# Key pages of the sample attention during layer 0's input GEMM, value pages one step per prompt unit

### What does this kernel compute?

```python
def _fox_sample(q, k_new, v_new, logf_new, k_pool, v_pool, lf_pool, page_table):
    b, l, h, d = q.shape
    past = page_table.shape[1] * k_pool.shape[1]
    k_all = jnp.concatenate([k_pool[page_table].reshape(b, past, h, d).astype(k_new.dtype), k_new], axis=1)
    v_all = jnp.concatenate([v_pool[page_table].reshape(b, past, h, d).astype(v_new.dtype), v_new], axis=1)
    lf_all = jnp.concatenate([lf_pool[page_table].reshape(b, past, h).astype(jnp.float32),
                              logf_new.astype(jnp.float32)], axis=1)
    c = jnp.cumsum(lf_all, axis=1).transpose(0, 2, 1)
    sc = jnp.einsum('bqhd,bkhd->bhqk', q, k_all).astype(jnp.float32) * (FOX_HD ** -0.5)
    sc = sc + c[:, :, past:, None] - c[:, :, None, :]
    ...
    p = jax.nn.softmax(sc, axis=-1).astype(v_all.dtype)
    return jnp.einsum('bhqk,bkhd->bqhd', p, v_all).reshape(b, l, h * d)
```

### What was edited?

- x is stored to a DRAM scratch before the GEMM's second pair. Its SBUF area then holds `kpage`, `qb`, `sc` and `s_nat`. During the attention, after value step 32, x is read back.
- The q of the sample rows is turned right after the q pairs of the GEMM, and stored, so that key steps can begin with the k and v pairs.
- 43 key steps stand on VectorE beside the k, v and u tiles, 8 beside the turned rows, 13 in the pooling mixer; none in the attention.
- The cached forget gates come with one indirect DMA of 128 rows (4 KB each), and are transposed by eight TensorE instructions inside the GEMM. Before, 128 DMAs of 4 KB fetched them.
- Suffix sums and sample softmax move to units 0 and 1. Value steps run one per unit from n = 2 on, through their own `vpage`.
- GpSimd makes the first two prompt masks after all its key multiplies.

```diff
-        x = sb("x", [P, DC, TOK])
+        x_area = ExitStack()
+        x = sb("x", [P, DC, TOK], F32, x_area)
+        x_area.close()
+        kpage = sb("kpage", [P, 4, 2, FW])
+        qb = sb("qb", [P, 2, FW])
+        sc = sb("sc", [P, DECB, FH, NPG + 1])
+        s_nat = sb("s_nat", [DECB, 4, FW])
...
+        vpage = sb("vpage", [P, 4, 2, FW], F32, xs_area)
+        s_own = sb("s_own", [FH, 2, FW], F32, xs_area)
...
+        def load_tile(sp, s, g, src):
+            sp.wait_ge(hi_ready, 2 * g - 1 + s)
+            sp.wait_ge(lo_ready, 2 * g - 1 + s)
+            sp.dma_start(raw_w[:, s], src).then_inc(w_loaded[s], 16)
...
+            sp.wait_ge(sem("xT_copied"), NT + 1)
+            sp.dma_start(x_d, x[:]).then_inc(sem("x_back"), 16)
...
         def sp_ab_in(sp):
...
+            for i in (("ab_q", 1), ("ab_kv", 0), ("ab_kv", 1)):
+                for s in range(2):
+                    load_tile(sp, s, G0[i[0]] + i[1], ab_tile(i[0], 2 * i[1] + s))
+            sp.wait_ge(pe_steps, step("gate_turned"))
...
+            sp.wait_ge(sem("x_back"), 16)
+            sp.wait_ge(sem("xs_lo"), DC)
+            sp.wait_ge(sem("q_stored"), 16)
+            tiles_left = [(name, i, s) for name, i in (("ab_kv", 2), ("ab_kv", 3), ("ab_u", 0), ("ab_u", 1), ("ab_out", 0)) for s in range(2)]
+            for u in range(N_STEP):
+                b, slot = u // (NPG // 2), u % 4
+                if u >= 4:
+                    sp.wait_ge(pages_used, u - 3)
...
+                for e in range(2):
+                    sp.dma_start(kpage[:, slot, e], A["cache_fox_k"][0, ds(page(sp, 2 * u + e), 1)].rearrange("a t h d -> (a t) (h d)")
+                                 ).then_inc(page_loaded[slot], 16)
+                if u % 4 == 3 and tiles_left:
+                    name, i, s = tiles_left.pop(0)
+                    load_tile(sp, s, G0[name] + i, ab_tile(name, 2 * i + s))
...
         def pe_ab_in(pe):
             pe_stream(pe, "ab_q", xs, split=(sem("xs_lo"), 0))
-            pe_stream(pe, "ab_kv", xs)
+            pe.wait_ge(dve_steps, step("gate_biased"))
+            for s in range(2):
+                pe.wait_ge(set_free[s], G1["ab_q"])
+            for c in range(4):
+                mm = pe.transpose(ps[0:DECB, 7, P * c:P * (c + 1)], proj[:, c, SEQ:TOK], ident[:])
+            mm.then_inc(pe_steps, mark("qT_ready"))
+            pe_stream(pe, "ab_kv", xs, part=(0, 1))
+            pe.wait_ge(sem("lf_loaded"), 16)
+            pe.wait_ge(act_steps, step("q_rows"))
+            for h in range(FH):
+                mm = pe.transpose(ps[:, 6 + h // 4, P * (h % 4):P * (h % 4 + 1)],
+                                  lf_rows.rearrange("j (t h) -> j h t", h=FH)[:, h], ident[:])
+            mm.then_inc(pe_steps, mark("lfT_ready"))
+            pe_stream(pe, "ab_kv", xs, part=(1, 4))
+            pe.wait_ge(dve_steps, step("lf_turned"))
...
         def act_ab_in(act):
...
+            act_stream(act, "ab_q", evac_to(0, FD ** -0.5))
+            act_softplus(act, "gate", FH)
+            act.wait_ge(sem("x_back"), 16)
+            act.wait_ge(sem("xs_lo"), DC)
+            act.wait_ge(pe_steps, step("qT_ready"))
+            act.copy(s_nat[:, 0], ps[0:DECB, 7, :]).then_inc(act_steps, mark("q_rows"))
+            act.wait_ge(act_steps, step("q_rows"))
+            act.dma_start(q_d, s_nat[:, 0]).then_inc(sem("q_stored"), 16)
+            act_stream(act, "ab_kv", evac_to(4, 1.0))
...
         def dve_ab_in(dve):
             dve_stream(dve, "ab_q")
             dve_gates(dve)
-            dve_stream(dve, "ab_kv")
-            dve_gate_sums(dve)
-            dve_stream(dve, "ab_u")
+            u = 0
+            for g in range(G0["ab_kv"], G1["ab_u"]):
+                if g == G0["ab_u"]:
+                    dve_gate_sums(dve)
+                for s in range(2):
+                    split_lo(dve, 1 - s, g + s)
...
+                    if g > G0["ab_kv"] or s:
+                        for _ in range(3 if g == G0["ab_kv"] else 4):
+                            dve_keys(dve, u)
+                            u += 1
...
         def dve_naturals(dve):
...
+                dve_keys(dve, KEYS_AB + i)
...
         def dve_pool(dve):
...
+                for u in range(KEYS_POOL + (N_STEP - KEYS_POOL) * g // 4, KEYS_POOL + (N_STEP - KEYS_POOL) * (g + 1) // 4):
+                    dve_keys(dve, u)
...
-        KEYS_END = 48
-        VALUES_FROM = 50
-        V_PER_TILE = N_STEP // (N_ATT + 2 - VALUES_FROM)
+        KEYS_AB = 43
+        KEYS_POOL = KEYS_AB + NT
+        VALUES_FROM = 2
...
         def sp_pages(sp):
...
+            sp.wait_ge(dve_steps, step("new_scores"))
+            for u in range(N_STEP):
+                sp.wait_ge(pages_used, N_STEP + u - 3)
                 for e in range(2):
+                    sp.dma_start(vpage[:, u % 4, e], A["cache_fox_v"][0, ds(page(sp, 2 * u + e), 1)].rearrange("a t h d -> (a t) (h d)")
+                                 ).then_inc(page_loaded[u % 4], 16)
+                if u == N_STEP // 2:
+                    sp.wait_ge(sem("stored"), 16 * 13)
+                    sp.dma_start(x[:], x_d).then_inc(sem("x_back"), 16)
...
         def pool_attention(pool):
+            for u in range(N_STEP):
+                pool_keys(pool, u)
+            pool_own(pool)
             pool_mask(pool, 0)
+            pool_mask(pool, 1)
+            pool_sample_softmax(pool)
+            for h in range(2, FH):
+                pool_mask(pool, h)
...
         def pe_attention(pe):
...
-                if 8 <= n < 12:
-                    pe_suffix(pe, n - 8)
+                if n == 0:
+                    for q in range(4):
+                        pe_suffix(pe, q)
...
-                for u in value_steps(n):
-                    pe_sample_values(pe, u)
+                if n >= VALUES_FROM:
+                    pe_sample_values(pe, n - VALUES_FROM)
```

More of the change, by code:

```diff
@@ L95, in hybrid_step @@
         page_idx = sb("page_idx", [1, DECB * NPG], I32)
+        page_col = sb("page_col", [DECB * NPG, 1], I32)
         lf_new = sb("lf_new", [P, DECB * FH])
@@ L154, in hybrid_step @@
         pT = sb("pT", [P, 2, NT, P], F32, xs_area)
[L155 to L166, removed]
+        vp_area = ExitStack()
+        s_qk = sb("s_qk", [DECB, FW], F32, vp_area)
+        vp_area.close()
+        vpage = sb("vpage", [P, 4, 2, FW], F32, xs_area)
+        s_own = sb("s_own", [FH, 2, FW], F32, xs_area)
+        win = sb("win", [P, 2, TOK], F32, xs_area)
         xs_area.close()
@@ L225, in hybrid_step @@
         suf = kst[:].rearrange("p a n -> p (a n)")
+        lf_rows = kst[:].rearrange("p a n -> p (a n)")
+        s_prob = lf_pg[:].rearrange("p b g h -> p (b g h)").rearrange("p (b h g) -> p b h g", b=DECB, h=FH)
         STEPS = {
-            "pe": ("colsT_ready", "gate_logits0", "gate_logits1", "gate_logits2", "gate_turned", "gate_sums",
+            "pe": ("colsT_ready", "gate_logits0", "gate_logits1", "gate_logits2", "gate_turned", "qT_ready", "lfT_ready", "gate_sums",
                     "gate_rowsT", "stateT_ready", "ulastT_ready", "s_natT_ready", "s_values_ready",
@@ L348, in hybrid_step @@
         c_d = scratch("c_d", [FH, SEQ])
+        x_d = scratch("x_d", [P, DC, TOK])
         chains = {}
@@ L382, in sp_setup @@
             sp.dma_start(page_idx[:], A["page_table"].rearrange("b g -> (b g)").unsqueeze(0)).then_inc(sem("pages_in"), 16)
+            with nc.allow_non_contiguous_dma(reason="one index per partition"):
+                sp.dma_start(page_col[:], A["page_table"].rearrange("b (g o) -> (b g) o", o=1)).then_inc(sem("pages_in"), 16)
+            sp.wait_ge(sem("xT_copied"), NT + 1)
+            sp.dma_start(x_d, x[:]).then_inc(sem("x_back"), 16)
         def pool_setup(pool):
@@ L469, in sp_stream, with part_of, pe_stream @@
                 loop(sp, n - skip, lambda i: load_pair(sp, g0 + skip + i, *src(i + skip), nk=nk))
-        def pe_stream(pe, name, act_in, nk=DC, n=NB, width=TB, split=None):
-            g0, cnt = G0[name], G1[name] - G0[name]
+        def part_of(name, part):
+            lo, hi = part or (0, G1[name] - G0[name])
+            return G0[name] + lo, hi - lo, lo
+        def pe_stream(pe, name, act_in, nk=DC, n=NB, width=TB, split=None, part=None):
+            g0, cnt, _ = part_of(name, part)
             if split and split[0] is sem("ln_lo"):
@@ L483, in pe_stream, with act_stream @@
             loop(pe, cnt, body)
-        def act_stream(act, name, evac=None, ahead=False):
-            g0, cnt = G0[name], G1[name] - G0[name]
+        def act_stream(act, name, evac=None, ahead=False, part=None):
+            g0, cnt, c0 = part_of(name, part)
             def body(i, last=False, first=False, ahead=False):
@@ L495, in body @@
                     settle(act)
-                    evac(0, i, g)
+                    evac(0, c0 + i, g)
                 if not last:
@@ L501, in body @@
                     settle(act)
-                    evac(1, i, g)
+                    evac(1, c0 + i, g)
```

(113 more changed lines are left out.)

27 lines of the change are left out of this document (10 added, 17 removed).

### Where does the old version spend its time?

The page is one execution under the profiler, slowest core; times in us unless marked ns, Lnnn a source line. Parts: engine busy times, 40 slices in busy tenths (PEclk is TensorE's granted clock), DMA queues, the critical chain, the costliest instruction groups (busy, mean ns, idle before and its releaser), DMA issues.

```text
span 4042.7 us, 55900 instructions
## 1 busy us (share of the span) xinstructions
PE 3584.0 (89%) x21060; PEld 3248.2 (80%) x21060; DVE 1514.9 (37%) x2160; ACT 1005.0 (25%) x1325; POOL 586.3 (15%) x367
## 2 busy tenths in 40 slices
PE   7978899979988999999779986668899799999996
PEld 6955533969778999999778975658896799999996
DVE  1159922442444212222431438654343522221225
ACT  2123321142323101111232323432332311111112
POOL 2337700210022000000220014002100300000003
PEclk9977899999999999999889998889999899999997
DMA  2235655133411111111122112331352111111111
GB/s 82 54 107 162 185 162 171 57 109 106 144 42 34 45 47 47 42 47 43 30 68 71 47 44 89 126 120 52 104 171 75 30 47 47 43 45 47 47 35 54
DMA packets 370178, 311.19 MB, mean 77 GB/s; under 512 B 23520, under 2 KB 312721, under 8 KB 369923
## 3 DMA queue, kind: packets, MB, share of 16 engines
q1 hardware_dynamic: 354351, 291.40, 23.9%
q10 hardware_dynamic: 11620, 17.77, 1.3%
q0 software_dynamic: 4096, 0.53, 0.2%
HBM read 283.46 MB, written 26.51 MB: 77 GB/s over the span
## 4 chain that ended last, share of the span: by engine, by line
PE 73%; DVE 11%; issue 5%; DMA 4%; POOL 3%; ACT 3%; SPq 2%; ACTq 0%; DVEq 0%; POOLq 0%
PE ps L302 62%; PE ps L1062 2%; POOL kpage L981 2%; PE ps L1494 1%; PE ps L1516 1%; DVE spl_w L287 1%; PE ps L1472 1%; DVE acc L2111 1%; PE ps L600 1%; DMA acc<-spill_d 1%; DVE x L1289 1%; SPq L953 1%; DMA raw_w<-in_w_xv 1%; ACT x L1303 1%; POOL x L1295 1%
## 5 line engine op out<-in xcount | busy, mean ns | idle before, releaser
L302 PE MATMUL ps<-xs,spl_w 128*128 128x344 f32 x12528 | 2006.8, 323 | 53.4 <-DVE spl_w L287 25.2
L302 PEld LDWEIGHTS ps<-xs,spl_w 128*128 128x128 f32 x12528 | 2000.8, 190 | 57.5 <-issue 27.2
L287 DVE TENSOR_TENSOR spl_w<-raw_w,spl_w 128x1024 fp32r<-128x1024 f32 x268 | 327.1, 1220 | 839.5 <-ACT spl_w L283 835.5
L302 PE MATMUL ps<-hs,spl_w 128*128 128x344 f32 x3168 | 512.5, 325 | 27.5 <-DVE hs L1707 27.5
L302 PEld LDWEIGHTS ps<-hs,spl_w 128*128 128x128 f32 x3168 | 510.9, 192 | 29.0 <-issue 29.0
L283 ACT CAST spl_w<-raw_w 128x1024 fp32r<-128x1024 f32 x268 | 279.4, 1042 | 390.6 <-PE ps L302 362.6
L1243 POOL MEMSET sum_x<- 128x1032 f32 x6 | 5.9, 982 | 1739.2 <-DVE hs L1707 1374.0
L1705 DVE TENSOR_TENSOR sum_x<-sq,ps 128x1032 f32<-128x1032 f32 x44 | 54.1, 1229 | 351.5 <-PE ps L302 351.5
L1251 POOL TENSOR_TENSOR sum_x<-sum_x,x 128x1032 f32<-128x1032 f32 x48 | 115.9, 2414 | 474.7 <-DVE x L1211 188.1
L1295 POOL TENSOR_TENSOR x<-x,sum_x 128x1032 f32 x48 | 138.5, 2893 | 200.4 <-DVE x L1289 200.4
L981 POOL TENSOR_TENSOR kpage<-kpage,qb 128x1024 f32<-128x1024 f32 x64 | 156.3, 2459 | 65.5 <-DMA kpage<-in_cache_fox_k 65.3
(11 more groups left out here) (344 smaller groups left out, 3224.1 us busy)
## 6 DMA issues: line engine op xcount, KB each, us to landing
kpage<-in_cache_fox_k SPq DMA_DIRECT2D x128, 256.0 KB, 2.9
kpage<-in_cache_fox_v SPq DMA_DIRECT2D x128, 256.0 KB, 2.9
raw_w<-in_w_gate SPq DMA_DIRECT2D x44, 512.0 KB, 3.8
raw_w<-in_w_up SPq DMA_DIRECT2D x44, 512.0 KB, 3.8
mkv<-in_cache_mem_k SPq DMA_DIRECT2D x16, 1024.0 KB, 8.2
mkv<-in_cache_mem_v SPq DMA_DIRECT2D x16, 1024.0 KB, 5.1
raw_w<-in_w_down SPq DMA_DIRECT2D x32, 512.0 KB, 3.8
raw_w<-in_w_in_cd SPq DMA_DIRECT2D x28, 512.0 KB, 3.8
```

Of the source, the lines that this page charges most:

```text
L287: dve.tensor_tensor(spl_w[:, s, 1], raw_w[:, s], spl_w[:, s, 0].bitcast(F32), ALU.subtract).then_inc(lo_ready, 1)
L302: mm = pe.matmul(ps[:, 3 * s + t, 0:width], spl_w[:, s, a, k], part[:, k, width * t:width * (t + 1)], start=(k == 0 and step == 0), stop=( ...
```

### How fast was the old version?

| | |
|---|---|
| median of three runs | 4042.88 us (4037.15 to 4042.89) |
| span of the profiled execution | 4042.7 us |
| TensorE matmul busy | 3584.0 us (89%) |
| VectorE, ScalarE, GpSimd busy | 1514.9, 1005.0, 586.3 us |
| input GEMM of layer 0 | 52.5 to about 237 us |
| naturals and pool | about 237 to 292 us |
| attention, key steps beside it | 292 to 508 us |
| sample softmax | 510 to 521 us |
| value steps | 528 to 697 us |

### What did the forecast say?

TensorE was to bound values and 62 units at 321 us; with 22 and 35, 378 us against 405 us, 27 us less. Minus 5 and 3, a gain of 19 us: 4023 us, range 3996 to 4052.

### Faster or slower?

The edit hardly moved the run time (-0.36%).

The changed kernel took 4027.45 us (median of five runs, 4025.91 to 4030.50) against 4042.89 us before (five runs, 4037.15 to 4043.47). The ratio is 0.9964 with a 95% interval of 0.9954 to 0.9975: a gain of 15 us, or 0.36%. The two profiled executions differ by 17.0 us (spans of 4025.7 and 4042.7 us).

A forecast was written before the change was run, and what follows sets the result against it.

The forecast's parts named there:

- The relief of the attention: Prompt attention: 64 key reductions of 1.21 us, 77 us of VectorE, leave, as does GpSimd's multiply, 2.46 us a step.
- Which unit bounds the new attention: Attention after the change: TensorE bounds value steps and 62 prompt units, 113 + 198 + 10 = 321 us.
- the column sums: Attention: matmul work on TensorE beside value steps and prompt units, some 9 us, entered as 10 us in the sum.
- the 3.2 us each that it had assumed: Prompt units without value steps: near 3.0 us each from 14 units in about 41 us; 3.2 us taken.
- The first two units, with the suffix sums and the sample softmax: Start of the attention: suffix sums and sample softmax come first with little beside them, about 35 us.
- The stage before the attention: Between GEMM and attention: 21 key steps bring 25 us of reductions and waits for GpSimd, 22 us longer.
- some 45 us: Stage before the attention: the time GpSimd alone needs there, with 21 key steps.
- The GEMM and the way back of x: GEMM: one drain for q and eight transposes, 5 us; attention: x reload may hold value pages 3 us.
- The route to a slower kernel: Pages in one in-order queue delay GEMM tiles 2 to 3 us; mixed units 5.3, not 5.0: about 4065 us; slower 0.21.

### Why the total came out as predicted, and which step did not

**The main cause.** The kernel got 15 us faster (4042.89 to 4027.45 us) because GpSimd's multiplies of key pages (64 of 128x1024 elements, 2.4 us each, 60 of them beside the prompt attention before) no longer run there, where VectorE's normalizations had to wait for them. The attention became 53 us shorter, and leaving out the multiplies alone makes it 49 us shorter. It is no more than 15 us because 21 of the 64 key steps (a step is two pages: a multiply on GpSimd, a reduction on VectorE) now run beside the turned k and v rows and the pooling mixer, where VectorE waits for GpSimd in the same way: these two stages grew by 33 us, and the GEMM by 3 us. Both halves are shown by runs. The kernel before with only the multiplies left out took 3992.8 us, 50 us less, with its attention at 358.6 us instead of 407.6 us, against 354.5 us in the changed kernel, though all of the reductions were still in it. The changed kernel with only the 21 late multiplies left out took 4002.4 us, 25 us less, and its pooling mixer fell from 60.5 to 40.5 us. With the 21 late steps left out whole it took 3989.2 us, 38 us less.

A rule that gives such waits is in the Trainium skill, "SBUF — State Buffer", section "SBUF: two separate sides": VectorE and GpSimd share one port pair as an exclusive lock, wanted by VectorE's two-port modes and, against a GpSimd instruction that reads SBUF, by its instructions with two SBUF inputs, and held for a whole instruction. Which mode an instruction ran in no trace shows, but this case's traces agree in the durations: beside GpSimd's multiplies a VectorE copy of 128x4 elements and a product of 128x8 elements took 2.19 us each, and 0.17 us without them; reductions (1.21 us) and copies out of PSUM (0.68 us for 128x512) were not lengthened.

**The relief of the attention: size right, reason half wrong.** The prediction took 77 us of reductions off VectorE as the main item and named the multiplies beside them. It set the attention at 49 us shorter and it was 53 us. But the reductions were the smaller part. The kernel before without them took 4033.6 us, 9 us less: its attention was 23 us shorter, and its pooling mixer 19 us longer, as GpSimd then multiplied twelve times beside it and not four. Without the multiplies it was 50 us less, its attention 49 us shorter, which leaves at most some 4 us of the 53 for the reductions once the multiplies are gone. VectorE's busy time of 201 in 216 us (292 to 508 us) looked like a sum of work, and 71 us of it were normalizations at 1.52 us each that need 0.53 us.

**Which unit bounds the new attention: right.** The prediction had TensorE at 321 us for 64 value steps and 62 prompt units. From the first value step to the end of the last one it took 320 us (358.8 to 679.3 us), TensorE being busy 319 of the 324 us to the next stage. The sum held; its terms, 113 us for the value steps, 198 for the units and 10 for the column sums, are not confirmed one by one, but with the value steps out of the way 48 units took 153.4 us, the 3.2 us each that it had assumed. The first two units, with the suffix sums and the sample softmax, took 30.7 us where it said 35. The spread of the value steps, which the sum did not need, brought next to nothing: with the value steps back at four per unit from unit 50 on, the kernel took 4030.5 us.

**The stage before the attention: this step failed.** The prediction gave the turned rows and the pooling mixer 22 us more for the 21 key steps, by 25 us of reductions and waits for GpSimd. It was 32.8 us more: 9.4 us in the turned rows, 23.4 us in the pooling mixer. What was mis-sized is the waiting for GpSimd. It took GpSimd to need some 45 us there; 21 multiplies at its own 2.46 us are 52 us, and they took 54.8 us. Nor had it a term for VectorE's small instructions, which wait through them. In the pooling mixer the 13 multiplies cost 20 us (60.5 us with, 40.5 us without them) and the reductions 10 us (30.3 us without either), less the 6 to 7 us that such waits had cost the kernel before (its mixer took 37.1 us, and 31.0 us without its multiplies). In the turned rows, key steps in front of VectorE's copies and the k and v stores beside the page loads (DMA engines 0.99 busy, 317 GB/s) each seem to hold the row chain at about 27 us: it took 28.2 us with both, 26.5 us without the multiplies, 26.6 us without the loads (one run), and 20.5 us without the late key steps.

**The GEMM and the way back of x: a little too dear.** The prediction charged 5 us for the pause in which TensorE waits for the last of q, and for the transposes in the GEMM; it was 3.0 us (a wait of 1.2, transposes of 0.6 and 1.0 us). It charged 3 us for x coming back; no value step waited for a DMA. The route to a slower kernel had weight tiles delayed by 2 to 3 us each behind the pages in one queue, and units with a value step at 5.3 us. Neither occurred: the GEMM's products kept TensorE busy for 184.0 us against 183.9 us, after 2.8 us of waiting in both kernels, and the 62 units with value steps took 320 us, 5.0 us each without the 8 us of the column sums.

The sum: 4 us more relief, 2 and 3 us less cost, and 11 us more before the attention make 17 us in the profiled spans where 19 us were forecast. The right total rests on a step that was off by half, offset by three that were too careful; so near a total is in part luck. (The 4023 us of the forecast are its 4042.9 less 19 rounded down.)

### What carries over to other kernels?

Before moving VectorE's work, compare the mean of the same instruction shape with and without GpSimd busy beside it: here a busy time that lengthened from 0.17 to 2.19 us was a wait, and it was GpSimd's instruction that had to move or go. In this kernel GpSimd's multiplies cost least beside a stage whose VectorE does few instructions with slack between them (the GEMM, where 43 key steps cost nothing measurable but the 3 us of the q pause and the transposes), and most beside chains of many small VectorE instructions (20 us for 13 multiplies in the pooling mixer). Giving the last 21 steps another place, or another multiply, has up to 38 us in it here.

### What did the runs show of the hardware?

- Waiting for GpSimd is booked as VectorE's busy time, not as idle time: about 46 of 201 us by the normalizations of the first part of the attention alone (47 of them, 1.52 us each against 0.53 us in the changed kernel).
- TensorE's granted clock, a mean of stretches at its two levels of 2.4 and 1.2 GHz, was lower where TensorE waited more: 0.53 to 0.56 in the pooling mixer (busy 16 of 37 and 17 of 61 us), 0.76 in the first part of the attention before (186 of 218 us) and 0.91 there with the multiplies left out (154 of 171 us), 0.97 in the changed kernel's value stretch (319 of 324 us). The same work of that first part, some 770 matmuls, thus kept TensorE busy 31 us longer with the multiplies than without them. How much of the 47 us of the stretch came through the clock is not shown.
- A GEMM with TensorE busy throughout lost nothing while the DMA engines moved 238 GB/s at 0.78 busy and GpSimd and VectorE worked beside it for 98 and 74 of 114 us.
- Page loads and row stores together drove the DMA engines to 0.99 busy at 317 GB/s, and ScalarE's wait for the stores of the k rows grew from 1.1 us in the kernel before to 13.4 us.
